# Dense 4096-point position transform replaced by a two-pass real transform over rows and columns

**Profile.** One profiled execution on the slowest core, in us unless ns is written; L12 is line 12 of the kernel. 1 busy time (PEld: TensorE's weight loads), 2 busy tenths in 40 slices (PEclk: granted clock), 3 DMA queues, 4 the chain that ended last, 5 costly groups with the idle time before them and its releaser, 6 DMA issues.

```text
span 1592.3 us, 20355 instructions; the slowest of 8 cores (1575.8 to 1592.3 us)
## 1 busy us (share of the span) xinstructions
PE 1304.1 (82%) x6772; PEld 611.7 (38%) x6772; DVE 561.1 (35%) x765; ACT 448.0 (28%) x713; POOL 180.4 (11%) x149
## 2 busy tenths in 40 slices
PE   2038768772878869999996999878799999999997
PEld 0013323332555534344342444334344444444443
DVE  0136666651555550000001222248433333333332
ACT  0047457435554540000001222146211211112110
POOL 1000000000000000000000434214150310400000
PEclk8559879885666669999997999988899999999999
DMA  9432222107333116743342100155341312400012
GB/s 150 81 106 68 66 80 61 59 4 123 55 54 54 28 53 172 199 147 135 122 153 54 40 27 14 37 123 212 67 119 27 80 54 33 100 1 1 33 74 106
DMA packets 43157, 126.08 MB, mean 79 GB/s; under 512 B 4656, under 2 KB 17200, under 8 KB 38960
## 3 DMA queue, kind: packets, MB, share of 16 engines
q1 hardware_dynamic: 21024, 89.26, 16.6%
q0 software_dynamic: 22032, 35.53, 14.7%
HBM read 151.91 MB, written 8.39 MB: 101 GB/s over the span
## 4 chain that ended last, share of the span: by engine, by line
PE 69%; DMA 11%; DVE 8%; ACT 6%; issue 5%; POOL 1%; DVEq 0%; ACTq 0%; POOLq 0%; SPq 0%
PE ps_all L892 15%; PE ps_all L913 14%; PE ps_all L725 7%; PE ps_all L727 7%; PE ps_all L429 5%; DMA arena<-w_in 4%; PE ps_all L766 4%; PE ps_all L769 4%; PE ps_all L574 3%; DMA arena<-w 2%; PE ps_all L593 2%; PE ps_all L857 2%; PE ps_all L772 2%; PE ps_all L776 2%; DVE arena L359 2%
## 5 line engine op out<-in xcount | busy, mean ns | idle before, releaser
L892 PE MATMUL ps_all<-arena 128*128 128x512 bf16 x1024 | 237.0, 381 | 6.0 <-DVE arena L359 3.4
L913 PE MATMUL ps_all<-arena 128*128 128x512 bf16 x1024 | 223.5, 379 | 0.0
L725 PE MATMUL ps_all<-arena 128*128 128x512 bf16 x512 | 197.8, 386 | 11.8 <-DVE arena L737 9.8
L727 PE MATMUL ps_all<-arena 128*128 128x512 bf16 x512 | 197.8, 386 | 0.0
L896 ACT ACTIVATE arena<-ps_all 128x512 f32<-128x512 f32 x128 | 76.4, 597 | 359.6 <-PE ps_all L892 358.3
L429 PE MATMUL ps_all<-arena 128*128 128x512 bf16 (+1 forms) x544 | 140.2, 418 | 37.4 <-DVE arena L359 37.4
L892 PEld LDWEIGHTS ps_all<-arena 128*128 128x128 bf16 x1024 | 93.9, 98 | 146.5 <-issue 49.5
L913 PEld LDWEIGHTS ps_all<-arena 128*128 128x128 bf16 x1024 | 100.2, 98 | 120.8
L898 DVE SCALAR_TENSOR_TENSOR arena<-ps_all,arena 128x512 bf16<-128x512 f32 x128 | 88.5, 691 | 155.1 <-ACT arena L896 155.1
L919 DVE TENSOR_TENSOR arena<-ps_all,arena 128x1024 f32<-128x1024 f32 x64 | 78.4, 1224 | 137.8 <-PE ps_all L913 137.8
L580 ACT ACTIVATE arena<-ps_all 128x640 bf16<-128x640 f32 x128 | 89.1, 704 | 74.4 <-PE ps_all L574 48.9
(11 more groups left out here) (88 smaller groups left out, 1260.8 us busy)
## 6 DMA issues: line engine op xcount, KB each, us to landing
arena<-dft SPq DMA_DIRECT2D x32, 1024.0 KB, 4.9
arena<-x SPq DMA_DIRECT2D x48, 512.0 KB, 3.7
arena<-w SPq DMA_DIRECT2D x32, 512.0 KB, 3.7
arena<-w_ada POOLq DMA_DIRECT2D x12, 1024.0 KB, 8.4
arena<-w_in POOLq DMA_DIRECT2D x16, 512.0 KB, 6.2
arena<-w POOLq DMA_DIRECT2D x32, 256.0 KB, 4.2
out<-arena SPq DMA_DIRECT2D x16, 512.0 KB, 2.7
arena<-w_o SPq DMA_DIRECT2D x8, 512.0 KB, 3.6
```

Source lines behind the costliest of these rows:

```text
L725: e.matmul(bank(4 + gq), lhsT=Vt[:, g, gq * 256:gq * 256 + 128], rhs=dtab[db][:, 0, ti, :], start=(g == 0), stop=False)
L727: ins = e.matmul(bank(4 + gq), lhsT=Vt[:, g, gq * 256 + 128:gq * 256 + 256], rhs=dtab[db][:, 1, ti, :], start=False, stop=(g == 31))
L892: ins = e.matmul(bank(kf), lhsT=W1q[b][:, kc, fc * 128:(fc + 1) * 128], rhs=h2T[:, kc, tb * 512:(tb + 1) * 512], start=(kc == 0), stop=(kc ...
L913: ins = e.matmul(Dp[:, half * 512:(half + 1) * 512], lhsT=aTq[ab][:, fc, tl * 128:(tl + 1) * 128], rhs=W2q[b][:, fc, half * 512:(half + 1) ...
```

**Old kernel.**

| what | before |
|---|---|
| time, median of 3 runs | 1591.14 us |
| profiled execution, span of the slowest core | 1592.3 us |
| TensorE matmul busy | 1304.1 us, 82% of the span |
| VectorE / ScalarE / GpSimd busy | 561.1 / 448.0 / 180.4 us |
| matmuls of the dense transform (two lines) | 197.8 + 197.8 us busy, 1024 of 128x512 |
| DMA | 126.08 MB, mean 79 GB/s |
| mean granted TensorE clock, slowest core | 0.872 of full speed |

**Reference program.**

```python
# x: (4, 4096, 1024); 8 heads of 64; Fourier width 512 in 4 groups of 128; token grid 64 x 64
def _fourier_mix(u):
    """Real part of orthonormal 2-D DFT over (positions, group channels)."""
    b, s, _ = u.shape
    uf = u.astype(jnp.float32).reshape(b, s, N_FOURIER_GROUPS, FOURIER_GROUP_DIM)
    y = jnp.fft.fft2(uf, axes=(1, 3), norm="ortho").real
    return y.reshape(b, s, FOURIER_WIDTH).astype(u.dtype)

def reference(...):
    mod = jax.nn.silu(c) @ w_ada[l] + b_ada[l]          # shift, scale, gate, twice
    h = _rmsnorm(x, norm1_w[l]) * (1.0 + scale1) + shift1
    z = h @ w_in[l] + b_in[l]
    q, k, v, u, g_a, g_b = jnp.split(z, split_pts, axis=-1)
    ...
    y_na = _neighbourhood_attention(q, k, v, rpb[l]) @ w_na_out[l]
    y_fn = _fourier_mix(u) @ w_fn_out[l] + b_fn_out[l]
    merged = jax.nn.sigmoid(g_a) * y_na + jax.nn.sigmoid(g_b) * y_fn
    x = x + gate1 * (merged @ w_o[l])
    h2 = _rmsnorm(x, norm2_w[l]) * (1.0 + scale2) + shift2
    x = x + gate2 * (jnp.square(jax.nn.relu(h2 @ w_mlp_in[l])) @ w_mlp_out[l])
```

**Modification.** The input projection stores u with rows and columns of the 64 x 64 grid exchanged (uT by column, then row). Before attention a first pass takes 32 blocks of two columns: a real channel transform of 128 to 128 values, one matmul with a 64-point table over rows (kept to 32 + 1 row frequencies, real and imaginary parts packed in 128 partitions), and writes the result to a DRAM scratch of 4 MB (fsc). It is read back as Af, 32 row frequencies by 512 channels, with real and imaginary parts of 64 columns on the partitions, while attention runs. After attention a second pass makes the output positions with 256 matmuls of 64 columns over those tables (T2), eight pairs to a bank, the second of a pair for 65 channels only. w_fn is loaded ahead of it and multiplied once by a 128x128 matrix (bfly) that takes the place of the left-out half of the channel transform. Wg moves to a part of SBUF that is free after attention and is loaded from there on in 16 pieces of 128 columns, two to a tile of its own, and w_na behind them.

```diff
-    ccs_d = din("cst_cs", [128, 256])
-    dft_d = din("dft", [32, 128, 4096], BF16)
+    ccs_d = din("cst_cs", [128, 128])
+    f1_d = din("dft1", [128, 128], BF16)
+    t2_d = din("dft2", [128, 32, 2, 64], BF16)
+    bfly_d = din("cst_bfly", [128, 128])
+    fsc_d = nc.dram_tensor("fsc", [2, 64, 32, 512], BF16, kind="Internal").ap()
...
-                            out=uT[:, gq, Sx * 512:(Sx + 1) * 512], in0=bank(k), scalar1=bin_pp[:, 12 + gq:13 + gq],
+                            out=uT[:, gq, :, Sx * 8:(Sx + 1) * 8],
+                            in0=bank(k).rearrange("p (r c) -> p c r", r=8), scalar1=bin_pp[:, 12 + gq:13 + gq],
...
+        Vt = [V(179 * KB + i * KB, [128, 512], BF16) for i in range(4)]
+        Ag = [V(183 * KB + i * 4 * KB, [128, 4, 512], BF16) for i in range(3)]
+        t_Vt = [Tile() for _ in range(4)]
+        t_Ag = [Tile() for _ in range(3)]
+        fsc_w = fsc_d.rearrange("c n k x -> c n (k x)").rearrange("c (t j) (k x) -> c (j k) t x", j=2, k=32)
+        fsc_ops = []
+
+        def fft_v(t):
+            k = t % 3
+
+            def mm(e):
+                ins = None
+                for gq in range(4):
+                    ins = e.matmul(bank(k)[:, gq * 128:(gq + 1) * 128],
+                                   lhsT=uT[:, gq, 2 * t:2 * t + 2, :].rearrange("p a b -> p (a b)"), rhs=cs_t,
+                                   start=True, stop=True)
+                return ins
+            S.op("pe", mm, reads=t_uT + [t_const], writes=[t_bank[k]])
+            S.op("act", lambda e: e.activation(out=Vt[t % 4], in_=bank(k), func=AF.Copy),
+                 reads=[t_bank[k]], writes=[t_Vt[t % 4]])
+
+        def fft_1(t):
+            k = 3 + t % 3
+            ag = (t // 4) % 3
+            S.op("pe", lambda e: e.matmul(bank(k), lhsT=f1_t, rhs=Vt[t % 4], start=True, stop=True),
+                 reads=[t_Vt[t % 4], t_const], writes=[t_bank[k]])
+            S.op("dve", lambda e: e.tensor_copy(out=Ag[ag][:, t % 4, :], in_=bank(k)),
+                 reads=[t_bank[k]], writes=[t_Ag[ag]])
+            if t % 4 == 3:
+                for c in range(2):
+                    fsc_ops.append(dma("sp", fsc_w[c][:, t - 3:t + 1, :], Ag[ag][c * 64:(c + 1) * 64, :, :],
+                                       reads=[t_Ag[ag]]))
+
+        for t in range(32 + 2):
+            if t < 32:
+                fft_v(t)
+            if t >= 2:
+                fft_1(t - 2)
+        S.barrier()
+        Af = V(131 * KB, [128, 32, 512], BF16)
+        t_Af = [Tile() for _ in range(4)]
+        fsc_r = fsc_d.rearrange("c n k x -> (c n) k x")
+        for i in range(4):
+            dma("sp", Af[:, i * 8:(i + 1) * 8, :], fsc_r[:, i * 8:(i + 1) * 8, :], writes=[t_Af[i]],
+                extra_deps=fsc_ops)
...
-        Vt = V(14 * KB, [128, 32, 1024], BF16)
-        YT = V(78 * KB, [128, 4, 2048], BF16)
-        dtab = [V(179 * KB, [128, 2, 4, 512], BF16), V(187 * KB, [128, 2, 4, 512], BF16)]
-        t_Vt = [Tile() for _ in range(32)]
-        t_YT = [Tile() for _ in range(4)]
-        t_dtab = [Tile(), Tile()]
+        Wg = V(46 * KB, [128, 8, 2048], BF16)
+        YT = V(78 * KB, [128, 4, 32, 64], BF16)
+        Wna = V(147 * KB, [128, 4, 1024], BF16)
+        T2 = V(179 * KB, [128, 32, 2, 64], BF16)
+        Wfr = V(14 * KB, [128, 4, 1024], BF16)
+        Wfn = V(195 * KB, [128, 4, 1024], BF16)
+        t_YT = Tile()
+        t_Wg, t_Wna, t_Wfn, t_Wfr, t_T2 = [Tile() for _ in range(8)], Tile(), Tile(), Tile(), Tile()
         t_PS = [Tile() for _ in range(4)]
-        for g in range(32):
-            vp = PS[g % 2]
-
-            def mm(e, g=g, vp=vp):
+        dma("sp", T2, t2_d, writes=[t_T2])
+        wg_v = win_v[:, :, 2048:4096].rearrange("p k (g o c) -> p k g o c", g=2, o=8)
+        dma("pool", Wfr, wfn_d.rearrange("(a p) n -> p a n", p=128), writes=[t_Wfr])
+        Wgo = Wg.rearrange("p k (g o c) -> p k g o c", g=2, o=8)
+
+        def load_wg(oc):
+            for g2 in range(2):
+                dma("pool", Wgo[:, :, g2, oc, :], wg_v[:, :, g2, oc, :], writes=[t_Wg[oc]])
+
+        load_wg(0)
+        for i in range(8):
+            gq, half = i // 2, i % 2
+            k = i % 2
+            S.op("pe", lambda e, gq=gq, half=half, k=k: e.matmul(
+                bank(k), lhsT=bfly, rhs=Wfr[:, gq, half * 512:(half + 1) * 512], start=True, stop=True),
+                reads=[t_Wfr, t_const], writes=[t_bank[k]])
+            S.op("act", lambda e, gq=gq, half=half, k=k: e.activation(
+                out=Wfn[:, gq, half * 512:(half + 1) * 512], in_=bank(k), func=AF.Copy),
+                reads=[t_bank[k]], writes=[t_Wfn])
+        load_wg(1)
+        for oc in range(2, 8):
+            load_wg(oc)
+        YTc = YT.rearrange("p g r c -> p g c r")
+        fb = [0]
+
+        def fft_2(j, gq):
+            k = 2 + fb[0] % 6
+            ev = "act" if fb[0] % 2 == 0 else "dve"
+            fb[0] += 1
+            ps = bank(k).rearrange("p (s r) -> p s r", r=32)
+
+            def mm(e):
                 ins = None
-                for gq in range(4):
-                    ins = e.matmul(vp[:, gq * 256:(gq + 1) * 256], lhsT=uT[:, gq, g * 128:(g + 1) * 128], rhs=cs_t,
-                                   start=True, stop=True)
+                for i in range(8):
+                    kp = 8 * j + i + 1
+                    if kp < 32:
+                        m = 15 if j < 3 else 14
+                        slots = slice(i, m + 1 - i, m - 2 * i)
+                    else:
+                        kp = 0
+                        slots = slice(7, 16, 8)
+                    e.matmul(ps[:, slots, :], lhsT=Af[:, kp, gq * 128:(gq + 1) * 128], rhs=T2[:, kp, 0, :],
+                             start=True, stop=True)
+                    ins = e.matmul(ps[0:65, slots, :], lhsT=Af[:, kp, gq * 128:gq * 128 + 65],
+                                   rhs=T2[:, kp, 1, :], start=True, stop=True)
                 return ins
-            last_v = S.op("pe", mm, reads=t_uT + [t_const], writes=[t_PS[g % 2]])
-            if g % 2 == 0:
-                S.op("act", lambda e, g=g, vp=vp: e.activation(out=Vt[:, g, :], in_=vp, func=AF.Copy),
-                     reads=[t_PS[g % 2]], writes=[t_Vt[g]])
+            S.op("pe", mm, reads=t_Af + [t_T2], writes=[t_bank[k]])
+            if j < 3:
+                parts = [(0, 8, 8 * j + 1), (8, 8, 56 - 8 * j)]
             else:
-                S.op("dve", lambda e, g=g, vp=vp: e.tensor_copy(out=Vt[:, g, :], in_=vp),
-                     reads=[t_PS[g % 2]], writes=[t_Vt[g]])
-        Wg = V(131 * KB, [128, 8, 2048], BF16)
-        Wna = V(195 * KB, [128, 4, 1024], BF16)
-        t_Wg, t_Wna, t_Wfn = Tile(), Tile(), Tile()
-        for kc in range(8):
-            dma("pool", Wg[:, kc, :], win_v[:, kc, 2048:4096], writes=[t_Wg], extra_deps=[last_v])
-        dma("pool", Wna, wna_d.rearrange("(a p) n -> p a n", p=128), writes=[t_Wna])
-        t_acc = [Tile() for _ in range(4)]
-        for sb in range(4):
-            for sl in range(8):
-                blk = sb * 8 + sl
-                db = blk % 2
-                dma("sp", dtab[db].rearrange("p a b c -> p (a b c)"), dft_d[blk], writes=[t_dtab[db]])
-
-                def mm(e, sl=sl, db=db):
-                    ins = None
-                    for ti in range(4):
-                        g = sl * 4 + ti
-                        for gq in range(4):
-                            e.matmul(bank(4 + gq), lhsT=Vt[:, g, gq * 256:gq * 256 + 128], rhs=dtab[db][:, 0, ti, :],
-                                     start=(g == 0), stop=False)
-                            ins = e.matmul(bank(4 + gq), lhsT=Vt[:, g, gq * 256 + 128:gq * 256 + 256],
-                                           rhs=dtab[db][:, 1, ti, :], start=False, stop=(g == 31))
-                    return ins
-                S.op("pe", mm, reads=[t_dtab[db]] + t_Vt[sl * 4:sl * 4 + 4], writes=t_acc)
+                parts = [(0, 15, 25), (15, 1, 0)]
+            for s0, n, c0 in parts:
+                if ev == "act":
+                    S.op("act", lambda e, s0=s0, n=n, c0=c0: e.activation(
+                        out=YTc[:, gq, c0:c0 + n, :], in_=ps[:, s0:s0 + n, :], func=AF.Copy),
+                        reads=[t_bank[k]], writes=[t_YT])
+                else:
+                    S.op("dve", lambda e, s0=s0, n=n, c0=c0: e.tensor_copy(
+                        out=YTc[:, gq, c0:c0 + n, :], in_=ps[:, s0:s0 + n, :]),
+                        reads=[t_bank[k]], writes=[t_YT])
+
+        for j in range(4):
             for gq in range(4):
-                if gq % 2 == 0:
-                    S.op("act", lambda e, gq=gq, sb=sb: e.activation(out=YT[:, gq, sb * 512:(sb + 1) * 512],
-                                                                     in_=bank(4 + gq), func=AF.Copy),
-                         reads=t_acc, writes=[t_YT[sb]])
-                else:
-                    S.op("dve", lambda e, gq=gq, sb=sb: e.tensor_copy(out=YT[:, gq, sb * 512:(sb + 1) * 512],
```

(78 more changed lines are left out.)

**Forecast.** Barrier-closed stages, each set by one thing: TensorE in the removed dense transform, DMA in the new closing stage. 36 + 12 + 85 + 4 = 137 us replace 292, a gain of 155: 1591 - 155 = 1436 us, range 1400 to 1478.

**Outcome.** Change in run time: -10.7%.

| | before | after |
|---|---|---|
| time, median | 1591.19 us | 1420.47 us |
| ratio to before | | 0.893, 95% interval 0.8915 to 0.8946 |
| profiled execution, span of the slowest core | 1592.3 us | 1417.0 us |
| mean of the eight cores' spans | 1584.0 us | 1412.6 us |
| TensorE / VectorE / ScalarE busy | 1304.1 / 561.1 / 448.0 us | 1085.9 / 577.9 / 472.6 us |

The change took 170.7 us off the median, about a tenth. One of the four runs of the kernel before took 1731.63 us, as some executions run in a slower state; the ratio and its interval leave it out.

What follows compares the result with a forecast made beforehand.

Steps and rivals of the forecast that it cites:

- channel transform, dense transform and w_fn wait, removed: Stretch from 565 to 857 us, after attention in the kernel before: all 292 us on the path go.
- first pass and its write to DRAM: Before attention: 32 blocks of about 1 us each, 32 us, and some 4 us for the last write.
- longer wait for btab: Before attention: the 4 MB read-back meets btab's load, which attention waits for; 12 us added.
- stage between attention and gates: After attention: about 76 us of w_in loads, then 8 us for w_na; the stage ends at 85 us.
- clock coming back after it: After the wait that closes the stage behind attention: the clock's return costs 4 us.
- w_in term: Closing stage: w_in's 16 pieces in nine rounds, about 76 us, possibly between 50 and 134 us.
- The dense transform is bound by TensorE: Dense position transform, kernel before: 208 of 222 us were matmul at clock share 0.97, table loads hidden.
- The two loads collide and cost 12 us: Before attention: the 4 MB scratch read-back meets btab's load, which filled the DMA engines for 24 us; 12 us added.
- DMA, not TensorE, ends the stage after attention: Closing barrier after attention: waits for w_in, at most two pieces under way, then w_na; 85 us.
- The rows' number sets the price of a round: w_in's load after attention: each round priced like w_ada, as many rows but four times longer, landing in 8.4 us.
- The second pass takes about 45 us, with w_fn ahead of it: Row transform after attention: 256 matmuls of 64 columns and 16 banks of evictions, about 45 us including w_fn preparation.
- The rival: w_in's load: 16384 packets at 0.38 us each on 16 engines, 389 us, about 1750 us total; slower by over 2%: 0.03.

**Why the prediction was right, and which terms were off.**

The main cause is the one it named: the dense position transform was 1024 matmuls of 512 columns at 0.216 us each, they kept TensorE busy for 208 of 222 us, and the change does without them. With the 30 MB of table loads left out of the kernel before, and all matmuls kept, the time only fell by 3.6 us; with half of the matmuls left out as well, it fell by a further 109.0 us, 0.213 us for each. The measured gain was 170.7 us (1591.19 to 1420.47), forecast 155. The stages that went were 36 us of channel transform, 244 us of dense transform and 11 us of waiting for w_fn.

The sum, term by term, in the traces of the slowest cores:

| term | said | measured |
|---|---|---|
| channel transform, dense transform and w_fn wait, removed | 292 | 291.4 (565.5 to 856.9) |
| first pass and its write to DRAM | 36 | 32.0 (btab issued at 386.7, was 354.8) |
| longer wait for btab | 12 | 12.7 (36.9, was 24.3) |
| stage between attention and gates | 85 | 78.5 (609.4 to 687.9) |
| clock coming back after it | 4 | 0.5 |

So 291.4 - 123.2 = 168.2 us up to the gates' start, and the clock's 0.5 us comes off behind it. The mean over eight cores is 168.5 (851.2 to 682.7 us), and what is left, 2 to 3 us, lies behind the gates' start, where the two kernels do the same work; no cause was looked for. The prediction took 137 us for what comes in, 13 us too much: the three terms that were off by more than 1 us (first pass, closing stage, clock) were all too high, so the forecast gain was too small. Its range isn't the one its bounds give: a w_in term of 50 or 134 us makes 1410 or 1494 us, and it said 1400 to 1478.

- "The dense transform is bound by TensorE": right, as above. The 32 MB of tables were hidden traffic.
- "The two loads collide and cost 12 us": right in place and size. With the read-back of the scratch held until btab had landed, btab's wait was 25.4 us and the kernel took 1409.04 us, 11 us less than with the change alone.
- "DMA, not TensorE, ends the stage after attention": right. With three quarters of the second pass left out the kernel took 1419.15 us, the same as with all of it. Its mechanism was nearly right: pieces in pairs, each round waiting for one before it. The term was over by 6.5 us, and partly by luck so little. It was nine rounds of 8.4 us, the landing time of a load with as many but four times longer rows, and 8 us for w_na behind them. The first round took 15.3 us, as the load of w_fn was ahead of it, which the sum had left out; the next seven took 6.9 us each (624.7 to 673.1), 10 us less in all than said. The last round and w_na together took 14.8 us, w_na's wait alone 12.7, not 8. A load of the same size and shape, w_fn, took 10.8 us alone in the kernel before, so no more than 2 us of that can be put down to the last w_in piece beside it.
- "The rows' number sets the price of a round": hardly. A round of two pieces with 1024 short rows each took 6.6 us, and a round of as many bytes in 128 long rows 6.2 us, when the pieces still waited for one another. With the long rows, and the same three quarters of the second pass left out, the kernel took 1413.19 us, 6.0 less than the 1419.15, but it also has one round less, and the trace puts 6.6 us of the stage on that. With the short-row pieces freed from waiting for one another instead, it took 1401.88 us, 17.3 less: the order of waits in the program was the larger cost.
- "The second pass takes about 45 us, with w_fn ahead of it": wrong, though it cost nothing. It ended at 675.2 us, 65.8 us after the stage began: 20.1 us for w_fn's load and multiplication, and 45.7 us for the 16 banks of evictions alone, 2.9 us each, as ScalarE and VectorE took turns on their one output tile, each waiting 3 us for the other. That leaves 12.7 us of slack, not 40. Whoever shortens w_in's load will meet it.
- "The clock returning costs 4 us": wrong. The first round of the gate stage took 8.1 us here (3.57 + 2.85 + 0.86 + 0.86), where a later round takes 5.2, but it took 7.6 us before (3.57 + 2.34 + 0.86 + 0.86), as TensorE also sat through a wait ahead of the gates there, at a clock share of 0.50 (the lower level, 1.2 GHz). A price that the old kernel paid as well isn't one of the change.
- The rival, each packet at 0.38 us whatever its length, didn't come: at that price 1024 rows take 24.3 us, and 1024 rows of 512 B landed in 5.1 us.

The Trainium skill, "DMA: Bandwidth & Descriptors", section "Specifications", says that transfers below 512 B lose line rate through a read-modify-write. The pieces of w_in write 256 B rows, and over the closing stage GpSimd's queue had 56 us of packet time with them and 39 us with long rows, which agrees in direction; whether the read-modify-write is the reason no run here shows.

**What to carry to other kernels.**

When a long compute stage is taken out, look at what hid under it: here a load issued over 47 us (602.8 to 649.7) in the kernel before became the stage's end. Before the size of its rows, see which loads wait for each other only since they share a tile or a barrier; freeing them gave 17 us, with three quarters of the second pass left out, without moving a byte less. When an experiment changes the shape of loads, count the rounds before and after: a round less can look like a faster row. And two engines that fill parts of one output take turns when it is one tile; a tile each should free them (argued, not run).

**What the runs showed of the hardware.**

An eviction's price depended on the step of its writes. ScalarE's 128x512 copy with unit step took 598 ns, and its 128x256 copy into YT, where neighbours lie 128 B apart, 1311 ns: 5.1 ns an element for 1.2. VectorE showed the same, 1298 ns for 256 elements and 689 for 512. By its copies of 256 and 480 elements into YT (1311 and 2304 ns) each further element costs ScalarE 4.4 ns. Groups by shape in the closing stage, after:

```profile
L800 ACT ACTIVATE arena<-ps_all 128x256 bf16<-128x256 f32 x12 | 15.7, 1311 | 15.8 <-DVE arena L804 15.1 <-PE ps_all L790 0.2
L804 DVE CAST arena<-ps_all 128x256 bf16<-128x256 f32 x12 | 15.6, 1298 | 38.9 <-ACT arena L800 38.2
...
L763 ACT ACTIVATE arena<-ps_all 128x512 bf16<-128x512 f32 x8 | 4.8, 598 | 19.6 <-PE ps_all L760 18.6
L800 ACT ACTIVATE arena<-ps_all 128x480 bf16<-128x480 f32 x2 | 4.6, 2304 | 6.0 <-DVE arena L804 6.0
```

The store of u that the change transposed, on the other hand, cost nothing: on VectorE 749 ns for 128x512, where it took 748 before. It reads PSUM with a step of 64 elements and writes runs of eight bf16, 16 bytes. The Trainium skill, "SBUF — State Buffer", section "Door 1: The DMA port swizzle", says that consecutive accesses within one 16-byte line go at full bandwidth, and that crossing lines at every access is slower. The two stores agree with it: with 16-byte runs no loss, with one element to a line over four times the price.

The DMA share of a stretch can pass 1 (1.15 over 55 us), as it adds packets that overlap. It isn't a floor for how short a stage can be made.
